# Three projections of 80 rows on column groups of TensorE: 64 rows in two groups, 16 rows in four

## The edit

For q, bg_cq and z a part is no longer one matmul of 80 rows by 512 columns. Rows 0 to 63 go to PSUM partitions 0 to 63 for the first 256 weight columns and to partitions 64 to 127 for the other 256; rows 64 to 79 go to partitions 0, 32, 64 and 96 for 128 weight columns each. The bank then holds 128 x 384 in place of 80 x 512. ScalarE copies that; TensorE turns it by two transposes and one matmul against chosen columns of the identity; VectorE takes it apart again, with two copies for each two blocks of 128 channels. q is first copied to SBUF and convolved there; the three rows before are no longer put in by the matmul but added from `past` after the first tap (step "state"), so turn_q, its load and its constants go. The last three rows of q are stored by four DMAs instead of one. c_g stays as it was.

```diff
+COL_TILED = ("q", "bg_cq", "z")
+TOP, REST = 64, N - 64
...
+                elif kind in COL_TILED:
+                    w = by_k(buffer(n), kind)[:, k, :]
+                    for x in range(2):
+                        mm(bank(BANK[g])[TOP * x:TOP * x + TOP, 0:256], XO[:, kk, 0:TOP], w[:, 256 * x:256 * x + 256], begins, ends)
+                    for j in range(4):
+                        q = mm(bank(BANK[g])[32 * j:32 * j + REST, 256:384], XO[:, kk, TOP:N], w[:, P * j:P * j + P], False, ends, within=True)
...
-                if kind == "q":
-                    pe.wait_ge(own_loaded, 16 * 2)
-                    pe.wait_ge(const_ready, CONSTS)
...
+                if kind in COL_TILED:
+                    rows = rows_q if kind == "q" else rows_m
+                    for t in range(2):
+                        pe.transpose(to[:, t * P:t * P + P], rows[:, t * P:t * P + P], ident[:])
+                    mm(to[:, 256:256 + 4 * REST], rows[:, 256:384], heads(ident[:])[:, :, 0:REST]).then_inc(*turn_pe.did(g, "t"))
+                    return
...
-                    v.tensor_copy(cqT[:, :, FROM:P], pre[:, 2:4, 0:N])
-                    v.tensor_copy(gateT[:], pre[:, 0:2, 0:N]).then_inc(*post_dve.did(g, "evac"))
+                    for x, to in enumerate((gateT, cqT[:, :, FROM:P])):
+                        lo, hi = turned_parts(g, slice(2 * x, 2 * x + 2))
+                        v.tensor_copy(to[:, :, 0:TOP], lo)
+                        q = v.tensor_copy(to[:, :, TOP:N], hi)
...
+            def turned_parts(g, blocks):
+                lo = turn_bank(g)[:, 0:256].rearrange("p (t x i) -> p x t i", t=2, x=2)[:, blocks.start // 2]
+                hi = turn_bank(g)[:, 256:256 + 4 * REST].rearrange("p (j i) -> p j i", j=4)[:, blocks]
+                return lo, hi
...
-                pre = heads(turn_bank(g))
+                pre = pre_m[:, 0, 0:HEADS * N].rearrange("p (h i) -> p h i", i=N)
+                if j == 0:
+                    for x in range(2):
+                        two = slice(2 * x, 2 * x + 2)
+                        lo, hi = turned_parts(g, two)
+                        v.tensor_copy(pre[:, two, 0:TOP], lo)
+                        q = v.tensor_copy(pre[:, two, TOP:N], hi)
+                    q.then_inc(*tap_dve.did(0, "pre"))
+                    settle(tap_dve)
...
+                if j == 0:
+                    settle(tap_dve)
+                    settle(past_dve)
+                    o = qT4[:, :, INJ - O0:INJ - O0 + PRE]
+                    v.tensor_tensor(o, o, past[:, 0, :, 0:HEADS].rearrange("p t h -> p h t"), ALU.add).then_inc(*tap_dve.did(0, "state"))
...
+                if kind in COL_TILED:
+                    f(to[:, 0:384], bank(BANK[g])[:, 0:384], ACT.Copy).then_inc(*rows_act.did(g, "rows"))
+                    if kind == "q":
+                        act.wait_ge(*rows_act.at(g, "rows"))
+                        for j in range(4):
+                            at = 32 * j + REST
+                            act.dma_start(a_conv_out[:, P * j:P * j + P], rows_q[at - PRE:at, 256:384]).then_inc(stored, 16)
+                    return
...
-                if kind == "q":
-                    act.wait_ge(*rows_act.at(g, "rows"))
-                    act.dma_start(a_conv_out[:, 0:WIDE], rows_q[N - PRE:N, :]).then_inc(stored, 16)
```

More of the change, by code:

```diff
@@ L377, in build @@
         lev = sb("lev", [P, LEVELS, P])
-        turn_q = sb("turn_q", [P, N])
         turn_f = sb("turn_f", [P, W])
@@ L609, in build @@
         past_dve = Steps(sem("past_dve"), [(x, ["j0", "m1", "j1", "m2", "j2"]) for x in "ab"])
-        tap_dve = Steps(sem("tap_dve"), [(0, [f"tap{j}" for j in range(4)])])
+        tap_dve = Steps(sem("tap_dve"), [(0, ["pre", "tap0", "state", "tap1", "tap2", "tap3"])])
         for kind in ("gates", "w_q", "bg_cq", "z", "c_g"):
@@ L692, in build @@
         block = ctx.enter_context(nc.Block())
-        STATES, ALL_STORES = 4, 1 + 5 + 2 * len(STORE_ROWS)
-        EARLY_CONSTS, ZEROS, CONSTS, STATE_READY, LATE_READY = 7, 12, 43, 16 * 2, 16
+        STATES, ALL_STORES = 4, 4 + 5 + 2 * len(STORE_ROWS)
+        EARLY_CONSTS, ZEROS, CONSTS, STATE_READY, LATE_READY = 7, 12, 40, 16 * 2, 16
         @block.sync
@@ L723, in _ @@
                     sp.dma_start(x_tok[:], x[W0:L, :]).then_inc(own_loaded, 16)
-                    sp.dma_start(rows_q[N:N + PRE, :], state_a_conv[0, 0][:, 0:WIDE]).then_inc(own_loaded, 16)
                     sp.dma_start(Sc[:, 1], c_state).then_inc(state_loaded, 16)
@@ L767, in _, with mm @@
         def _(pe):
-            def mm(out, lhsT, rhs, start=True, stop=True):
-                return pe.matmul(out, lhsT, rhs, start=start, stop=stop)
+            def mm(out, lhsT, rhs, start=True, stop=True, within=False):
+                return pe.matmul(out, lhsT, rhs, start=start, stop=stop, skip_group_check=within)
             def part(g, n, k):
@@ L863, in turn @@
                 to = turn_bank(g)
+                if kind in COL_TILED:
[4 more added lines that the diff above has]
+                    return
                 for j in range(COLS[kind] // P):
                     c = slice(j * P, (j + 1) * P)
-                    if kind == "q":
-                        q = mm(to[:, j * P:j * P + N], rows_q[0:N + PRE, c], turn_q[0:N + PRE, :])
-                    elif kind == "up":
+                    if kind == "up":
                         q = mm(to[:, j * P:j * P + W], rows_f[0:W + HALO, i % 2, c], turn_f[0:W + HALO, :])
@@ L871, in turn @@
                         q = pe.transpose(to[:, j * P:j * P + W], rows_a[0:W, i, c], ident[0:W, 0:W])
-                    elif kind in ("z", "c_g"):
-                        at = (j + (HEADS if kind == "c_g" else 0)) * N
+                    elif kind == "c_g":
+                        at = (j + HEADS) * N
                         q = pe.transpose(to[:, at:at + N], rows_m[0:N, c], ident[0:N, 0:N])
@@ L1234, in turned @@
                     v.wait_ge(const_ready, CONSTS)
-                    v.tensor_copy(cqT[:, :, FROM:P], pre[:, 2:4, 0:N])
-                    v.tensor_copy(gateT[:], pre[:, 0:2, 0:N]).then_inc(*post_dve.did(g, "evac"))
[L1237 to L1240, removed]
-                    v.wait_ge(*turn_pe.at(G_OF[("c_g", 0)], "t"))
-                    v.tensor_copy(to[:], turn_bank(g)[:, at:at + to.shape[1] * N].rearrange("p (h i) -> p h i", i=N)).then_inc(*post_dve.did(g, "evac"))
+                    for x, to in enumerate((gateT, cqT[:, :, FROM:P])):
+                        lo, hi = turned_parts(g, slice(2 * x, 2 * x + 2))
+                        v.tensor_copy(to[:, :, 0:TOP], lo)
+                        q = v.tensor_copy(to[:, :, TOP:N], hi)
+                    q.then_inc(*post_dve.did(g, "evac"))
+                elif kind == "z":
+                    v.wait_ge(*rgy_dve.at(0, "y"))
+                    v.wait_ge(*turn_pe.at(G_OF[("c_g", 0)], "t"))
+                    for x in range(2):
+                        two = slice(2 * x, 2 * x + 2)
+                        lo, hi = turned_parts(g, two)
+                        v.tensor_copy(zT[:, two, 0:TOP], lo)
+                        q = v.tensor_copy(zT[:, two, TOP:N], hi)
+                    q.then_inc(*post_dve.did(g, "evac"))
+                elif kind == "c_g":
+                    v.tensor_copy(cgT[:], turn_bank(g)[:, HEADS * N:6 * N].rearrange("p (h i) -> p h i", i=N)).then_inc(*post_dve.did(g, "evac"))
                 else:
@@ L1281, in res @@
                 v.wait_ge(slot_done, LAST_SLOT[g] + 1)
-                v.wait_ge(own_loaded, 16 * 2)
+                v.wait_ge(own_loaded, 16)
                 o = x_tok[:, b * WIDE:(b + 1) * WIDE]
@@ L1824, in l2sq @@
                     act.wait_ge(*post_act.at(G_OF[("q", 0)], "silu"))
-                    act.wait_ge(stored, 16)
+                    act.wait_ge(stored, 16 * 4)
                     f(rows_q[:], l2_of(4), ACT.Square).then_inc(*l2_act.did(4, "sq"))
@@ L2082, in turning @@
                 link(pool.memset(cqT[:, :, 0:FROM], 0.0))
-                for m, n, first, taps in ((turn_q, N, INJ - N0, PRE), (turn_f, W, INJ - W0, HALO)):
+                for m, n, first, taps in ((turn_f, W, INJ - W0, HALO),):
                     link(pool.memset(m[:], 0.0))
```

## The program it belongs to

```python
proj = rmsnorm(x) @ w_in                     # x: (frames, 1024), fp32
a_qkv, a_z, a_b, a_a, b_x, b_gate, c_q, c_f, c_i, c_g = split(proj)
qkv, a_conv_new = causal_dwconv(a_qkv, a_conv_prev, a_conv_w)   # width 4, takes the last 3 rows of before
q, k, v = split(silu(qkv))                   # q: 512 columns
o_a, s = gated_delta_rule(l2norm(q), l2norm(k), v, g, beta, s0)
o_a = rmsnorm(o_a) * silu(a_z)               # z: 512 columns
y_b = rg_lru(b_x) * gelu(b_gate)             # b_gate: 256 columns
o_c = hgrn2(silu(c_q), c_f, c_i) * silu(c_g) # c_q: 256 columns, one weight group with b_gate ("bg_cq")
x = x + concat(o_a, y_b, o_c) @ w_out
```

## The kernel as it stood

| what | value |
|---|---|
| time, median of 3 runs | 490.03 us (489.99 to 490.89) |
| the profiled execution's own time | 488.55 us |
| its span on the slowest core | 486.5 us (cores 482.3 to 486.5) |
| TensorE matmul busy | 442.1 us, 91%, 2131 instructions |
| TensorE weight load busy | 305.3 us, 63%, 2131 instructions |
| VectorE busy | 264.7 us, 54%, 577 instructions |
| ScalarE busy | 242.8 us, 50%, 431 instructions |
| GpSimd busy | 247.6 us, 51%, 227 instructions |
| chain that ended last | PE 67%, DVE 17%, ACT 8%, issue 6%, DMA 2% |

### One profiled run, no edit

The page is one execution under the profiler, slowest core; times in us unless marked ns, Lnnn a source line. Parts: engine busy times, 40 slices in busy tenths (PEclk is TensorE's granted clock), DMA queues, the critical chain, the costliest instruction groups (busy, mean ns, idle before and its releaser), DMA issues.

```text
span 486.5 us, 6292 instructions; the slowest of 8 cores (482.3 to 486.5 us)
## 1 busy us (share of the span) xinstructions
PE 442.1 (91%) x2131; PEld 305.3 (63%) x2131; DVE 264.7 (54%) x577; ACT 242.8 (50%) x431; POOL 247.6 (51%) x227
## 2 busy tenths in 40 slices
PE   3999999999998799798988999999999999998983
PEld 3687867868755578587867888344545555544542
DVE  0676898572458135575588321311243654756884
ACT  4636788953742743643343526042256445344752
POOL 1365877733524245375666814100158777837632
PEclk9999999999999999799998999999999999998998
DMA  7977241210234223312134212699999989898900
GB/s 216 325 227 270 77 129 44 89 41 2 88 121 139 86 88 116 143 45 88 49 94 162 88 43 71 214 299 330 343 323 297 318 257 287 286 287 280 318 0 25
DMA packets 23767, 81.54 MB, mean 168 GB/s; under 512 B 3118, under 2 KB 4006, under 8 KB 23608
## 3 DMA queue, kind: packets, MB, share of 16 engines
q1 hardware_dynamic: 22722, 78.38, 49.4%
q0 software_dynamic: 800, 2.74, 1.5%
q10 hardware_dynamic: 214, 0.03, 0.0%
HBM read 78.34 MB, written 2.80 MB: 167 GB/s over the span
## 4 chain that ended last, share of the span: by engine, by line
PE 67%; DVE 17%; ACT 8%; issue 6%; DMA 2%; ACTq 0%; DVEq 0%
PE pg L769 49%; PE pm L769 14%; ACT t_tmp L1651 2%; DVE t_uv L1262 2%; DVE t_WL L1171 2%; DVE t_more_WL L1171 2%; ACT L1651 2%; ACT t_WH L1651 1%; PE pm L992 1%; DVE t_uv L1255 1%; DVE t_ug L1255 1%; DMA t_kvT<-in_x_dram 1%; ACT t_more_WH L1651 1%; DVE t_tmp L1502 1%; DMA t_raw<-in_weights_dram 1%
## 5 line engine op out<-in xcount | busy, mean ns | idle before, releaser
L2041 POOL TENSOR_TENSOR t_WL<-t_raw,t_WH 128x512 fp32r<-128x512 f32 (+1 forms) x56 | 98.9, 1777 | 111.3 <-ACT t_WH L1651 111.0
L769 PEld LDWEIGHTS pm<-t_tmp 128*128 128x128 f32 x344 | 48.8, 194 | 16.7 <-issue 7.3
L769 PE MATMUL pm<-t_tmp 128*128 128x128 f32 x344 | 53.4, 281 | 4.6 <-ACT t_tmp L1651 4.6
L1651 ACT ACTIVATE t_tmp<-pm 128x512 f32<-128x512 f32 (+1 forms) x52 | 27.5, 530 | 49.3 <-PE pm L992 29.3
L1651 ACT ACTIVATE t_WH<-t_raw 128x512 fp32r<-128x512 f32 (+2 forms) x59 | 46.3, 806 | 11.2 <-PE pg L769 7.9
L769 PE MATMUL pg<-t_XH,t_WH 128*128 128x512 f32 (+1 forms) x120 | 50.4, 420 | 0.9 <-DVE t_XL L1164 0.8
L769 PE MATMUL pg<-t_XL,t_WH 128*128 128x512 f32 (+1 forms) x120 | 46.9, 390 | 0.0
L2147 POOL TENSOR_TENSOR t_tmp<-t_tmp,t_lev 128x256 f32<-128x256 f32 x40 | 30.3, 766 | 27.4 <-PE pm L992 12.7
L769 PE MATMUL pg<-t_XH,t_WL 128*128 128x512 f32 x112 | 43.8, 391 | 0.0
L1651 ACT ACT_TABLE_LOAD x27 | 34.6, 1283 | 1.7 <-PEq L2299 1.3
L1512 DVE SCALAR_TENSOR_TENSOR t_tmp<-pm,t_tmp 128x256 f32<-128x256 f32 x32 | 13.6, 424 | 39.8 <-PE pm L769 38.9
(11 more groups left out here) (355 smaller groups left out, 1016.7 us busy)
## 6 DMA issues: line engine op xcount, KB each, us to landing
t_raw<-in_weights_dram SPq DMA_DIRECT2D x76, 512.0 KB, 5.1
t_more_raw<-in_weights_dram SPq DMA_DIRECT2D x30, 512.0 KB, 6.7
t_last_raw<-in_weights_dram SPq DMA_DIRECT2D x28, 512.0 KB, 6.7
t_kvT<-in_x_dram SPq DMA_DIRECT2D x4, 512.0 KB, 7.4
t_tmp<-in_mem_prompt_dram SPq DMA_DIRECT2D x1, 1024.0 KB, 12.2
t_memT<-in_mem_cols_dram SPq DMA_DIRECT2D x1, 1024.0 KB, 15.0
t_Kn<-in_cache_mem_k_dram SPq DMA_DIRECT2D x1, 1024.0 KB, 7.4
t_Vn<-in_cache_mem_v_dram SPq DMA_DIRECT2D x1, 1024.0 KB, 8.1
```

What stands on the lines that cost most here:

```text
L769: return pe.matmul(out, lhsT, rhs, start=start, stop=stop)
L1651: return act.activation(out, in_, fn, **kw)
L2041: q = pool.tensor_tensor(low_of(n)[:, m], buffer(n)[:, m], high_of(n)[:, m].bitcast(F32), ALU.subtract)
```

## Measured

Change in run time: +1.4%.

| | before | after |
|---|---|---|
| time, median | 490.01 us (4 runs, 489.76 to 490.89) | 496.96 us (4 runs, 495.53 to 497.66) |
| ratio, 95% interval | | 1.0143 (1.0119 to 1.0167) |
| span by core | 482.3 to 486.5 us | 489.6 to 495.4 us |

A forecast was written before the change was run, and what follows sets the result against it. TensorE takes its work in order, so each part delays the next delta-rule step, with some 60% of its loss on the path. 490 + 3.5 (matmuls) + 1 (copies, add, stores) = 494.5 us, range 486 to 506.

The forecast's parts named there:

- The price of a part: TensorE, each part of q, the gates' group or z: likeliest 1.17 us, or about 1.0, in place of 0.85 us.
- the second pass of a group holds up the next: TensorE, inside a part: matmuls start in order, so only neighbouring column groups overlap; 1.17 us a part.
- the prediction's case of all groups at once: TensorE, inside a part: all column groups stream together, 0.43 + 0.21 = 0.64 us a part.
- a free change: TensorE, between matmuls: a change between 128 and 16 stationary columns shows no gap, so nothing was added for it.
- The share that counts: TensorE's chain between 122 and 190 us: some 60% of what a part gains or loses counts on the path.
- The term of 3.5 us: TensorE, 24 parts: 3 to 8 us more, of which 2 to 5 us on the path, entered as 3.5 us.
- The upper end, 506 us: TensorE, inside the parts: column groups run one after another, 1.71 us a part; top of the range.
- The rest: VectorE's nine more small copies and an add, and ScalarE's four stores for one: together 1 us more.
- The way to the other side: TensorE, 24 parts: all groups stream together, 3 us less on the path, less the 1 us: 488 us; faster 0.32.

## Afterwards

### Why the prediction came out where it did

The forecast was 494.5 us (490 before, 3.5 for the matmuls and 1 for the rest), the time 496.96. Direction and range held, the range being 20 us wide. The main cause of the measured 7 us is double: the six matmuls cost about 2 to 3 us (alone in the kernel before they gave 492.5 and 493.2 us beside 489.9), and the rest of the change costs about 4.6 us (with one matmul again in place of the six the changed kernel still took 493.8 us beside 489.2). In the stage of the parts, which became 4.8 us longer in the mean of the cores, the two add up: 2.0 us with the six matmuls alone, 2.7 us with all but them.

**The price of a part: right in size, by luck.** The prediction took 1.0 to 1.17 us for a part in place of 0.85, on the ground that the second pass of a group holds up the next, and that a change from 128 to 16 held columns costs nothing. The trace has 1.12 us. But the passes of neighbouring groups begin together (two at 123.81 us, two at 124.07, and all eight narrow passes are over in 0.41 us), so the groups were not held up, and the size came out for another reason. The streams alone are 0.64 us, the prediction's case of all groups at once; the other 0.48 us lie at the three changes of shape: 0.09 us ahead of the part, 0.28 within it (the wide passes take 0.26 and 0.32 us to the next start where their streams are 0.21 each, the narrow ones 0.34 where theirs are 0.21), 0.11 us in the first plain matmuls behind. Issued two parts together, with the same matmuls, the same loads and half the changes, a pair fell from 2.24 to 1.79 us, which is two streams and one such 0.48 (1.76). The lines that the prediction read as a free change were matmuls of 16 and of 8 held columns between ones of 128, all of them written from the first partition on; no line of before showed a matmul in another column group, and the price was not to be read from them. The Trainium skill, "TensorEngine Tiling (Array Packing)", Key Properties, says that tiles load and multiply in parallel and that a change of tiling mode drains the engine. The trace agrees with the first (passes that begin together); the 0.45 us that a pair saved is in line with the second, though no row shows the draining itself.

**The share that counts.** 60% of a part's loss was put on the path. Of 24 x 0.27 = 6.5 us the matmuls alone showed 2.0 us in their stage and 2 to 3.3 us at the end, 30 to 50%. The term of 3.5 us was somewhat large. (The upper end, 506 us, was given for groups one after another; by the prediction's own terms that case is 490 + 24 x 0.86 x 0.6 + 1 = 503.)

**The rest: 1 us forecast, about 4.6 measured.** This is the step that failed. The prediction counted the added work (nine small copies, an add, three more stores). It missed the first two of these three things; the third it counted, and its worth is not shown.
- A wait of TensorE became longer at a place where it already waited. With VectorE's longer way and the new turning as all that was left of the change (one matmul a part, one store, the tiles where they were) the kernel took 1.0057 (1.0039 to 1.0075) of the time before, 2.8 us. q's copies and its taps up to the next step of the delta rule take VectorE 2.66 us for 1.86, and TensorE's wait grew by that, 1.37 to 2.17 us. In five of eight cores the granted clock then fell to half (0.50), which cost 1.65 us more between cores that were alike up to there. Added work of 0.8 us thus cost the slower cores some 2.4. In the whole change the same 0.8 us is there (0.89 us of wait with the six matmuls alone, 1.69 with all of it), and four of eight cores fell to half clock behind it. Counted over the eight cores there are no more falls in this stage than before (eight, one of them twice as long, for eight), but before every core fell once, and after, four fell twice and four not at all; the time is that of the slowest core.
- Removing turn_q moved every tile behind it by 320 bytes, and 336 matmuls on XH and XL ahead of the stage went from 389 to 394 ns. With the tile kept, unused, they were back at 389 and that stage was 0.8 us shorter on each core. In the time it can't be told apart (1.0141 to 1.0143).
- Four stores hold ScalarE 1.43 us where one held it 0.51, in the chain. What that is worth is not shown. The kernel with everything but the six matmuls was 1.5 us longer in its first two stages than the one with VectorE's way alone (175.3 to 173.8); 0.8 of it is the layout, and the other 0.7 is no more than the clock makes: in the stage of the parts all eight cores of the one went to half clock twice, five of the other's (three went once), while TensorE's idle time there is nearly alike (7.8 and 7.7 us).

**The way to the other side.** All groups together was named as the way to 488 us at 0.64 us a part. The groups do run together; it did not come true because the changes of shape took back more than the streams gave, and because the rest alone would have undone it.

Left open: about 0.5 us in the stage ahead of the parts, which stays with the tile kept and is absent with the matmuls alone. In the one core compared it enters at a single pair of matmuls at 45 us, on the gates' sums, which starts 0.3 us later; what it waits for was not followed up. How the 0.48 us divide between emptying the array and loading the first weights of the new shape was not separated. Of the 4.6 us of the rest, 2.8 (VectorE's way and the turning) and 0.8 (the layout, in its stage) were measured; the remaining 1 us was not.

### What to carry to other kernels

Matmuls in column groups do run at once, also in fp32 with two passes, but the changes of the array's shape have a price (0.48 us for three here): strewn one part at a time between full matmuls they lost 0.27 us on a 0.85 us part, and two parts together still took 1.79 us for 1.71. An estimate from these numbers is that three together would gain (3 x 0.64 + 0.48 = 2.40 us for 2.56); no run shows it. Price a change by its whole tail: the copies that sort out the new layout land on the engine on which the next step waits, and a wait that grows by 0.8 us can take TensorE's clock with it, and the time goes by the core on which it does. A tile that is deleted moves all tiles behind it, so keep it in place when two kernels are compared.

### What the runs showed of the hardware

- The clock is decided core by core. In one execution two cores had the same wait of 2.17 us; behind it one went on at 2.4 GHz (granted 1.00 from 152 to 162 us) and one fell to 1.2 GHz for a part of it (0.83). In the changed kernel four cores kept the full clock from 140 to 182 us and passed the stage in 69.6 to 70.5 us; the four others fell twice and took 72.6 to 74.3. At a later wait of the same stage, 2.88 us before, all eight cores fell; with the six matmuls alone it was 2.35 us, and four fell.
- The place of its operands in SBUF changed the duration of a matmul of 512 columns by 5 ns in 389, by a shift of 320 bytes; from one start to the next it was 227 ns and became 233.
- Loading the held operands of column groups is quick: eight loads of 16 columns within 0.13 us, four of 64 within 0.20 us in the trace after.
